# A two-layer decoder trunk: output-weight scaling moved to the gate, a reordered round robin, split epilogue buffers

**Profiler page.** One profiled execution on the slowest core, in us unless ns is written; L12 is line 12 of the kernel. 1 busy time (PEld: TensorE's weight loads), 2 busy tenths in 40 slices (PEclk: granted clock), 3 DMA queues, 4 the chain that ended last, 5 costly groups with the idle time before them and its releaser, 6 DMA issues.

```text
span 9937.9 us, 161109 instructions; the slowest of 8 cores (9839.8 to 9937.9 us)
## 1 busy us (share of the span) xinstructions
PE 6270.6 (63%) x37552; PEld 4059.5 (41%) x37552; DVE 4292.8 (43%) x15080; ACT 3712.6 (37%) x13667; POOL 1458.3 (15%) x3297
## 2 busy tenths in 40 slices
PE   0046566766767666666667666676676666676676
PEld 0024433444334443444434443344434443344433
DVE  0025454444534545354444545345453544435444
ACT  0013254233633346232542336333362325423264
POOL 1122101121012100121011210121001210112100
PEclk9978777877778777887778777787778877777766
DMA  9981011211121011210112111210112001121011
GB/s 92 106 112 35 18 48 56 73 31 35 43 81 39 27 47 56 85 35 18 48 56 73 31 35 43 77 43 27 47 56 85 31 22 43 60 73 31 26 43 60
DMA packets 584174, 508.55 MB, mean 51 GB/s; under 512 B 142583, under 2 KB 543991, under 8 KB 582906
## 3 DMA queue, kind: packets, MB, share of 16 engines
q1 hardware_dynamic: 442094, 434.24, 14.0%
q0 software_dynamic: 133488, 40.93, 6.4%
q10 hardware_dynamic: 7680, 23.07, 0.6%
HBM read 516.07 MB, written 64.00 MB: 58 GB/s over the span
## 4 chain that ended last, share of the span: by engine, by line
PE 49%; DVE 16%; issue 16%; ACT 10%; POOL 6%; DMA 1%; DVEq 1%; ACTq 0%; POOLq 0%; SPq 0%
PE bank L208 46%; PE bank L211 3%; POOL blk_sm L223 3%; DVE h_P L226 2%; ACT blk_f L214 2%; DVE blk_h L223 2%; DVE blk_f L218 2%; POOL ep_big L223 1%; ACT w L214 1%; ACT ep_big L214 1%; DVE blk_f L220 1%; ACT blk_h L214 1%; ACT L214 1%; DVE Sg_b L226 1%; ACT junk L214 1%
## 5 line engine op out<-in xcount | busy, mean ns | idle before, releaser
L208 PE MATMUL bank<-xT,Wh 128*128 128x512 bf16 x4608 | 1473.0, 489 | 27.5 <-DVE xT L232 18.3
L223 POOL TENSOR_TENSOR blk_sm<-blk_sm,mhalf 128x1 f32<-128x1 f32 x1024 | 560.6, 547 | 4850.2 <-DVE blk_sm L220 3108.2
L208 PE MATMUL bank<-blk_f 128*128 128x128 f32 x8704 | 1186.7, 286 | 41.1 <-DVE blk_f L223 33.2
L208 PEld LDWEIGHTS bank<-blk_f 128*128 128x128 f32 x8704 | 1088.0, 195 | 146.2 <-issue 82.6
L208 PE MATMUL bank<-Wh,xT 128*128 128x384 bf16 (+2 forms) x7168 | 1136.4, 316 | 7.4 <-DVE xT L232 7.2
L214 ACT ACTIVATE blk_f<-bank 128x128 f32<-128x128 f32 x2816 | 741.6, 281 | 954.5 <-PE bank L208 481.4
L211 PE MATMUL bank<-ident,xres 128*128 128x128 f32 x1024 | 201.4, 370 | 1170.2 <-DMA xres<-x 618.7
L214 ACT ACTIVATE w<-bank 128x128 f32<-128x128 f32 (+1 forms) x1504 | 564.9, 381 | 902.0 <-PE bank L208 687.3
L208 PEld LDWEIGHTS bank<-xT,Wh 128*128 128x128 bf16 x4608 | 538.6, 120 | 802.9 <-issue 546.0
L208 PEld LDWEIGHTS bank<-Wh,xT 128*128 128x128 bf16 x7168 | 654.2, 102 | 495.1 <-issue 154.8
L211 PEld LDWEIGHTS bank<-ident,xres 128*128 128x128 f32 x1024 | 178.0, 197 | 1197.8 <-issue 1197.5
(11 more groups left out here) (163 smaller groups left out, 10031.2 us busy)
## 6 DMA issues: line engine op xcount, KB each, us to landing
Wh<-wu_even SPq DMA_DIRECT2D x128, 1024.0 KB, 5.4
Wh<-wu_odd SPq DMA_DIRECT2D x128, 1024.0 KB, 5.4
woutq<-wo_even SPq DMA_DIRECT2D x32, 1024.0 KB, 8.9
Wh<-wg_bf SPq DMA_DIRECT2D x32, 1024.0 KB, 9.3
woutq<-wo_odd SPq DMA_DIRECT2D x32, 1024.0 KB, 9.8
wu_even<-w_in_even POOLq DMA_DIRECT2D x32, 512.0 KB, 64.4
wu_odd<-w_in_odd POOLq DMA_DIRECT2D x32, 512.0 KB, 36.2
xres<-x SPq DMA_DIRECT2D x8, 2048.0 KB, 7.7
```

The costliest lines, as they stand in the source:

```text
L208: P.add("pe", lambda e: e.matmul(out, lhsT=lhsT, rhs=rhs, start=start, stop=stop), r, w)
L223: P.add(eng, lambda e: e.tensor_tensor(out, in0, in1, op), r, w)
```

**Old kernel.**

- time, median of 2 runs: 10,096.1 us (10,049.3 to 10,142.9)
- the profiled execution's own time: 9,939.4 us
- its span, slowest core: 9,937.9 us
- TensorE matmul busy: 6,270.6 us (63%)
- VectorE busy: 4,292.8 us (43%)
- ScalarE busy: 3,712.6 us (37%)
- GpSimd busy: 1,458.3 us (15%)
- granted TensorE clock, by core: 0.784 to 0.793
- chain that ended last, by engine: PE 49%, DVE 16%, issue 16%, ACT 10%, POOL 6%
- GpSimd's DMA queue (all the casts): 133,488 packets, 40.93 MB
- ScalarE's DMA queue (outputs and scaled weights): 7,680 packets, 23.07 MB

**Computes.**

```python
def rms_norm(x, g):
    xf = x.astype(jnp.float32)
    y = xf * lax.rsqrt(jnp.mean(jnp.square(xf), axis=-1, keepdims=True) + NORM_EPS)
    return (y * g.astype(jnp.float32)).astype(x.dtype)

# even layer: short gated convolution (A) beside gated DeltaNet (B)
    proj = x @ w_in                                   # 1024 -> 8208
    y_a = b_a * causal_depthwise_conv(c_a * h_a, conv_a_w) * jax.nn.silu(z_a)
    qkv = jax.nn.silu(causal_depthwise_conv(qkv, conv_b_w))
...
    o = gated_delta_rule(q, k, v, g, beta)            # 8 heads of 128
    o = rms_norm(o, gdn_norm_g) * jax.nn.silu(z_b.reshape(bsz, s, h, GDN_HEAD_DIM))
    return jnp.concatenate([y_a, o.reshape(bsz, s, wg)], axis=-1) @ w_out

# odd layer: HGRN2 (C)
    o = hgrn2_recurrence(heads(q), heads(k), heads(i_in), heads(logf))   # 16 heads of 128
    o = rms_norm(o, hgrn_norm_g) * jax.nn.silu(heads(z))
    return o.reshape(bsz, s, HGRN_WIDTH) @ w_out

# after each layer
        x = layer_norm(DEEPNORM_ALPHA * x + s, ln_g[i], ln_b[i])
        gate = jax.nn.sigmoid((x @ w_pl_gate[i]).astype(jnp.float32))
        x = x + ((p[i] @ w_pl[i]).astype(jnp.float32) * gate).astype(x.dtype)
```

**Modification.** The casts of the output weights become plain casts, as for the other weights, and the gain is multiplied into the gate (`zfl` in `front_B`, `zs` in `unit_H`) from a broadcast tile `gb4`. In `unit_B`, `rr` now takes the next head's `front_B` first in each round and steps it twice. In the epilogue each block has its own statistics tiles, and the blocks alternate between the two halves of `ep_big`, in the layer norm and again in the gate.

```diff
@@ -264,7 +264,6 @@
     lbb = xres_f[:, 0:4096].rearrange("p (a d) -> p a d", a=2)
     nhoml = T("nhoml", [128, 2048])
     aab = T("aab", [128, 16])
-    gcol = T("gcol", [128, 2])
     cwr = yT_f[0:4, 0:4096]
     cw = T("cw", [128, 32, 4])
     P.add("sp", lambda e: [e.dma_start(out=xres_f[:, 0:4096],
@@ -274,12 +273,8 @@
                            e.dma_start(out=cwr[0:3, 0:1024], in_=cwa_d),
                            e.dma_start(out=cwr[0:4, 1024:4096], in_=cwb_d),
                            ], (), ["xres", "yT", "aab"], chan=c_const, ninc=5)
-    c_g = P.chan()
     nc_allow = nc.allow_non_contiguous_dma(reason="tiny per-partition vectors")
     nc_allow.__enter__()
-    P.add("sp", lambda e: [e.dma_start(out=gcol[:, 0:1], in_=gng_d.rearrange("a d -> d a")),
-                           e.dma_start(out=gcol[:, 1:2], in_=hng_d.rearrange("a d -> d a"))],
-          (), ["gcol"], chan=c_g, ninc=2)
     TTN("dve", lbb[:, 0, :], lbb[:, 1, :], lbb[:, 0, :], ALU.subtract, ["xres"], ["xres"])
     ACT(lbb[:, 1, :], lbb[:, 0, :], AF.Tanh, ["xres"], ["xres"], scale=0.5)
     TS("dve", nhoml[:], lbb[:, 1, :], 0.25, -0.25, ALU.mult, ALU.add, ["xres"], ["nhoml"])
@@ -320,37 +315,22 @@
 
     ep_big = T("ep_big", [128, 2, D])
     pst = T("pst", [128, NB, 256])
-    wst = ep_big
-    wstb = pst[:].rearrange("p b f -> p (b f)").bitcast(BF16).rearrange("p (a d) -> p a d", a=2)
-    c_wst = [P.chan(), P.chan()]
-    c_wsto = [P.chan(), P.chan()]
-
-    def prep_wout(layer):
-        src = woe_d if layer == 0 else woo_d
-        first = 8 if layer == 0 else 0
-        for i, kc in enumerate(range(first, 16)):
-            par = i % 2
-            DMA("sp", wst[:, par, :], src[kc * 128:(kc + 1) * 128, :], c_wst[par], [], [("ep", par)])
-            TS("dve", wstb[:, par, :], wst[:, par, :], gcol[:, layer:layer + 1], None, ALU.mult, None,
-               [("ep", par), "gcol"], [("pstb", par)])
-            DMA("act", wo_bf[layer][kc * 128:(kc + 1) * 128, :], wstb[:, par, :], c_wsto[par],
-                [("pstb", par)], [("wo", layer)])
-        P.add("dve", lambda e: e.tensor_copy(gcol[:, layer:layer + 1], gcol[:, layer:layer + 1]),
-              ["gcol"], [("ep", 0), ("ep", 1), ("pstb", 0), ("pstb", 1), "ep_tmp", "ep_tg", "pst", "gcol"])
-        if layer == 0:
-            cast_plain(wo_bf[0][0:1024], woe_d[0:1024], ("wo", 0), 2)
+    gb4 = [T("gb4_0", [128, NB, 128]), T("gb4_1", [128, NB, 128])]
+    c_gb = P.chan()
+    P.add("sp", lambda e: [e.dma_start(out=gb4[l][:, b, :], in_=(gng_d, hng_d)[l][0].partition_broadcast(128))
+                           for l in range(2) for b in range(NB)], (), ["gb4"], chan=c_gb, ninc=2 * NB)
 
     cast_unit(0, 0)
     cast_plain(wba_bf, wie_d[:, 8192:8208], "wba", 1)
     for u in range(1, 16):
         cast_unit(0, u)
-    prep_wout(0)
+    cast_plain(wo_bf[0], woe_d, ("wo", 0), 4)
     cast_plain(wg_bf[0], wg_d[0], ("wg", 0), 2)
     cast_plain(wpl_bf[0], wpl_d[0], ("wpl", 0), 1)
     if n_layers > 1:
         for u in range(16):
             cast_unit(1, u)
-        prep_wout(1)
+        cast_plain(wo_bf[1], woo_d, ("wo", 1), 4)
         cast_plain(wg_bf[1], wg_d[1], ("wg", 1), 2)
         cast_plain(wpl_bf[1], wpl_d[1], ("wpl", 1), 1)
 
@@ -405,11 +385,9 @@
             CP("act" if c % 2 == 0 else "dve", xT[:, c, :], banks[b_][:], [bk(b_)], ["xT"])
 
     def epilogue(layer, t):
-        tmp = ep_big[:, 0, :]
-        tg = ep_big[:, 1, :]
-        st6 = T("ep_st6", [128, 2, 6])
-        mv = T("ep_mv", [128, 2])
-        rs = T("ep_rs", [128, 2])
+        st6s = [T("ep_st6_%d" % b, [128, 2, 6]) for b in range(NB)]
+        mvs = [T("ep_mv_%d" % b, [128, 2]) for b in range(NB)]
+        rss = [T("ep_rs_%d" % b, [128, 2]) for b in range(NB)]
         DMA("sp", wpl[:], wpl_bf[layer].rearrange("(c p) n -> p c n", p=128), c_wplc, [("wpl", layer)], ["wpl"])
         DMA("sp", pst[:], p_d[layer, t * TT:(t + 1) * TT, :].rearrange("(b p) f -> p b f", p=128), c_p, [], ["pst"])
         wov = wo_bf[layer].rearrange("(c p) n -> p c n", p=128)
@@ -427,16 +405,19 @@
                 STT(xres[:, b, q * 256:(q + 1) * 256], xres[:, b, q * 256:(q + 1) * 256], ALPHA, banks[bn][:, 0:256],
                     ALU.mult, ALU.add, ["xres", ("xres_b", b), bk(bn)], [("xres_b", b)])
         for b in range(NB):
+            st6, mv, rs = st6s[b], mvs[b], rss[b]
+            tmp, tk = ep_big[:, b % 2, :], ("epb", b % 2)
             for n in range(2):
-                P.add("dve", lambda e, n=n, b=b: e.bn_stats(out=st6[:, n, :], in_=xres[:, b, n * 512:(n + 1) * 512]),
-                      [("xres_b", b)], ["ep_st6"])
-            P.add("dve", lambda e: e.bn_aggr(out=mv[:], in_=st6[:].rearrange("p a s -> p (a s)")), ["ep_st6"], ["ep_mv"])
-            TS("dve", rs[:, 0:1], mv[:, 1:2], LN_EPS, None, ALU.add, None, ["ep_mv"], ["ep_rs"])
-            TTN("pool", rs[:, 0:1], rs[:, 0:1], mhalf[:], ALU.pow, ["ep_rs", "mhalf"], ["ep_rs"])
-            STT(rs[:, 1:2], mv[:, 0:1], -1.0, rs[:, 0:1], ALU.mult, ALU.mult, ["ep_mv", "ep_rs"], ["ep_rs2"])
-            ACT(tmp, xres[:, b, :], AF.Identity, [("xres_b", b), "ep_rs", "ep_rs2"], ["ep_tmp"], scale=rs[:, 0:1], bias=rs[:, 1:2])
-            TTN("pool", tmp, tmp, lnp[:, 0, :], ALU.mult, ["ep_tmp", "lnp"], ["ep_tmp"])
-            TTN("dve", xres[:, b, :], tmp, lnp[:, 1, :], ALU.add, ["ep_tmp", "lnp"], [("xres_b", b)])
+                P.add("dve", lambda e, n=n, b=b, st6=st6: e.bn_stats(out=st6[:, n, :], in_=xres[:, b, n * 512:(n + 1) * 512]),
+                      [("xres_b", b)], [("ep_st6", b)])
+            P.add("dve", lambda e, st6=st6, mv=mv: e.bn_aggr(out=mv[:], in_=st6[:].rearrange("p a s -> p (a s)")),
+                  [("ep_st6", b)], [("ep_mv", b)])
+            TS("dve", rs[:, 0:1], mv[:, 1:2], LN_EPS, None, ALU.add, None, [("ep_mv", b)], [("ep_rs", b)])
+            TTN("pool", rs[:, 0:1], rs[:, 0:1], mhalf[:], ALU.pow, [("ep_rs", b), "mhalf"], [("ep_rs", b)])
+            STT(rs[:, 1:2], mv[:, 0:1], -1.0, rs[:, 0:1], ALU.mult, ALU.mult, [("ep_mv", b), ("ep_rs", b)], [("ep_rs2", b)])
+            ACT(tmp, xres[:, b, :], AF.Identity, [("xres_b", b), ("ep_rs", b), ("ep_rs2", b)], [tk], scale=rs[:, 0:1], bias=rs[:, 1:2])
+            TTN("pool", tmp, tmp, lnp[:, 0, :], ALU.mult, [tk, "lnp"], [tk])
+            TTN("dve", xres[:, b, :], tmp, lnp[:, 1, :], ALU.add, [tk, "lnp"], [("xres_b", b)])
         for c in range(8):
             b_ = 4 + c % 4
             for b in range(NB):
@@ -458,6 +439,7 @@
             return wgv[c // 4][:, (c % 4) * 1024 + n * 512:(c % 4) * 1024 + (n + 1) * 512]
 
         for b in range(NB):
+            tg, tgk = ep_big[:, b % 2, :], ("epb", b % 2)
             for n in range(2):
                 for c in range(8):
                     MM(banks[n][:], xT[:, c, b * 128:(b + 1) * 128], wgs(c, n), ["xT", ("Wh", 0), ("Wh", 1)], [bk(n)],
@@ -465,12 +447,12 @@
                 for c in range(2):
                     MM(banks[2 + n][:], pT[:, c, b * 128:(b + 1) * 128], wpl[:, c, n * 512:(n + 1) * 512],
                        ["pT", "wpl"], [bk(2 + n)], start=(c == 0), stop=(c == 1))
-                ACT(tg[:, n * 512:(n + 1) * 512], banks[n][:], AF.Tanh, [bk(n)], ["ep_tg"], scale=0.5)
+                ACT(tg[:, n * 512:(n + 1) * 512], banks[n][:], AF.Tanh, [bk(n)], [tgk], scale=0.5)
                 STT(tg[:, n * 512:(n + 1) * 512], tg[:, n * 512:(n + 1) * 512], 1.0, banks[2 + n][:],
-                    ALU.add, ALU.mult, ["ep_tg", bk(2 + n)], ["ep_tg"])
-            STT(xres[:, b, :], tg, 0.5, xres[:, b, :], ALU.mult, ALU.add, ["ep_tg", ("xres_b", b)], [("xres_b", b)])
-        P.add("dve", lambda e: e.tensor_copy(mv[:, 0:1], mv[:, 0:1]),
-              [("xres_b", b) for b in range(NB)] + ["ep_mv"], ["xres", "ep_mv"])
+                    ALU.add, ALU.mult, [tgk, bk(2 + n)], [tgk])
+            STT(xres[:, b, :], tg, 0.5, xres[:, b, :], ALU.mult, ALU.add, [tgk, ("xres_b", b)], [("xres_b", b)])
+        P.add("dve", lambda e: e.tensor_copy(mvs[0][:, 0:1], mvs[0][:, 0:1]),
+              [("xres_b", b) for b in range(NB)] + [("ep_mv", 0)], ["xres", ("ep_mv", 0)])
 
     def conv_diag(g, ntap, scale):
         dg = T("diag", [128, 4, 128], BF16)
@@ -544,12 +526,14 @@
         ACT(egl[:], egl[:], AF.Exp, ["g_egl"], ["g_egl"])
         ACT(el[:], glp, AF.Exp, [bk(3)], ["g_el"])
 
-    def rr(gens):
+    def rr(gens, fast=None):
         gens = [g_ for g_ in gens if g_ is not None]
         while gens:
             for g_ in list(gens):
                 try:
                     next(g_)
+                    if g_ is fast:
+                        next(g_)
                 except StopIteration:
                     gens.remove(g_)
 
@@ -590,6 +574,7 @@
             yield
         ACT(zbs, zbv, AF.Tanh, [bk(3)], [zname], scale=0.5)
         STT(zfl[:], zfl[:], 1.0, banks[3][:], ALU.add, ALU.mult, [zname, bk(3)], [zname])
+        TTN("dve", zfl[:], zfl[:], gb4[0][:].rearrange("p b n -> p (b n)"), ALU.mult, [zname, "gb4"], [zname])
```

(3 more changed lines are left out.)

**Predicted.** Bounds: GpSimd's weight casts at the start, TensorE's idle time in delta-rule heads. Terms -130 - 365 + 19 + 50 - 15 = -441 us, shaded to -400, gave 9,690 us, range 9,450 to 9,900.

**Effect.** The kernel now needs 0.98% more time.

The changed kernel takes 10,131.4 us in the median of 27 runs (10,012.6 to 10,310.4), the kernel before 10,049.2 us in the median of 26 (9,916.3 to 10,196.6). The ratio is 1.0098, with a 95% interval of 1.0058 to 1.0139: about 1% slower, where 4% faster was forecast. Some executions of either kernel are slower because the cores of a die are granted a lower clock; the ratio leaves them out and the two medians do not, so it isn't exactly the quotient of the medians.

The account below looks back on a forecast made before the run.

Parts of the forecast that it names:

- two of three projections fill the idle time, 6.5 us a head, 365 us: Delta-rule heads: the next head's projections fill 6.5 of 16 us TensorE idle, in 56 heads, saving 365 us.
- the last levels lose filler: End of a delta-rule head's solve: moved work no longer fills gaps there; taken as inside the 6.5 us, no separate size.
- The strongest counter-case in the prediction: Delta-rule heads: front's copies and tanh, bunched ahead of blocks, lengthen early chain about 4 us; about 10,250 us; slower 0.04.
- the lower clock of the gap (0.52 and 0.63): Delta-rule heads: part of the moved work meets clock 0.52 and 0.63 against 0.80; taken as inside the 6.5 us.
- The gain multiply: Even layer's gate on VectorE: 64 added multiplies of 0.6 us, 38 us, half counted, adding 19 us.
- The odd layer's multiplies: Odd layer: 512 small added gain multiplies of about 0.25 us, 128 us, of which 50 us counted as added.
- The start: Before the first tile's convolutions: without staging, GpSimd's casts at 9.8 us per MB end sooner, saving 130 us.
- The epilogue: Layer norm and gate with split buffers: layer norm gains nothing, gate may give 15 us.
- the gate part: Gate in the epilogue with alternating buffers: may give 15 us.

**Why the prediction was wrong.**

**The main cause.** Each delta-rule head with a next head interleaved got 3.0 us longer (60.7 to 63.7 us; 140 us over the eight tiles). The next head's input copies, gate operations and convolution now stand ahead of the blocks' dependent steps on engines that go in order, and the granted clock there fell from 0.99 to 0.60. With the next head's front put first only while it projects, and its copies, gate and convolution left behind the blocks, a head took 58.8 us and the kernel 0.987 of the time before (0.977 to 0.996); the whole new order with everything else of the change gave 1.010. The new order put alone into the kernel before cost 1.3 of the 3.0 us. The other 1.7 came with the added gain multiply, which stands in the gate that was moved ahead; at the end of the front it cost 1.0 us less.

**The failed step: "two of three projections fill the idle time, 6.5 us a head, 365 us".** The filling happened: the products after which a block's solve can be prepared ended 3.5 us earlier (25.9 to 22.4 us). But the prediction moved only the projections in its sum, while the new order moves the whole generator. It treated the later work as "the last levels lose filler", inside the 6.5. In fact that filler had been cheap where it was: before, the solve from its first to its last level took 22.2 us with the twelve convolution matmuls in it; after, without them, 21.7. Taken out, they gave back 0.5 us and cost about 5 us ahead of the solve (they start from 27.1 to 32.1 us after the last state update of the head before; from 25 to 33 us the granted clock was 0.60). The strongest counter-case in the prediction named just this, front operations bunched ahead of the blocks, and gave it 4 us a head; the measured loss is 3.0.

**The clock was read as a small correction.** The prediction set the lower clock of the gap (0.52 and 0.63) against the moved work and put it inside the 6.5 us. What it missed is what the moved work had done for its successors: 16 projection matmuls in one dense stretch had stood just ahead of the solve, where the clock was 0.99; with them moved it was 0.60. Eight matmuls whose result nobody reads, put into TensorE's wait of 4.35 us ahead of the convolution, brought it back to 0.98 and shortened a head by 2.0 of the 3.0 us lost. So about two thirds of the loss is what the clock gives back; the last third stays at nearly full clock.

**The gain multiply** was put at 19 us in all in the even layer, by its own 0.6 us. It measures 0.69 us, but it stood in front of VectorE's first block operation, on which TensorE waits. In the new order it cost 10.2 us a tile, some 80 us in eight tiles: heads 1 to 7 take 426.6 us with the new order alone and 436.8 with the whole change, whose other parts don't touch the heads. With the multiply at the end of the front 6.0 of those 10.2 went away. In the old order it cost about 3 to 5 us a tile.

**The odd layer's multiplies** were put at 50 us. The fifteen heads take 359.7 us against 359.0: 0.65 us a tile, 5 us in all. The multiplies take 0.29 us each, but VectorE was busy only 190.4 us in 360 of this layer (177.9 before), so most of them fit into its idle time.

**The start** was put at 130 us and gave 28. GpSimd was past its casts 56 us earlier, not 130. The 9.8 us for each MB written was right at the end (9.9 us for a unit, 544.00 to 553.87) and wrong as a mean over the start: 47.2 MB were issued in 554 us, 11.7 us for each, and one gap between issues alone is 65 us. And the prediction stopped at the point where GpSimd lets VectorE go: it did not ask what the first weight load behind it meets. That was the tail of the casts and a wait of 38.5 us, where the kernel before waits 9.1.

**The epilogue** was judged rightly in the layer norm, and the gate part gave about half of what was put on it. The layer norm takes 24.4 and 24.6 us before, 24.6 and 24.6 after: ScalarE waited 892.0 us for VectorE's statistics before and 885.0 after, since VectorE still does a block's add ahead of the next block's statistics. The gate part gave 0.3 and 0.8 us a tile, 8 us in all against 15 forecast.

What stays open: the interplay of the order and the multiply beyond the multiply's place (4.2 us a tile) was only located, inside the solve, and not explained. The copies, the gate and the convolution were only moved together, so it isn't shown what each of them costs ahead of the blocks. That the start's DMA tail gives back half of its gain was read from the trace and not tested.

**What to carry to other kernels.**

When generators are interleaved on in-order engines, moving one forward moves all its steps: price each step by where it lands, and move only those that meet idle time. Work between the steps of a chain that is waiting anyway is nearly free; the same work ahead of the chain is paid for. Here the convolution cost 0.5 us among the levels of the solve and about 5 us ahead of them. Before taking a dense run of matmuls away from a place, look at the granted clock of what follows it, since that run may be what pays for it.

**What was not expected of the hardware.**

Adding matmuls made a stage faster: with eight 128x512 matmuls more per head on TensorE, heads 1 to 7 went from 436.8 to 424.9 us a tile, and 8 convolution matmuls behind them from 3.57 to 1.89 us. The kernel as a whole stood at 1.002 of the time before with them (0.996 to 1.008) and at 1.010 without (1.006 to 1.014); the intervals overlap, so it is the stage times that show the gain. In one head of the changed kernel the granted clock was 0.50, its lower level of 1.2 GHz, from 1982.5 to 1996.0 us: TensorE worked there in short bursts and waited 4.35 us once. In a head with the added matmuls, which began at 1989.79 us, it was 0.50 up to 1991.7 us and 1.00 from 1992 us on.

The Trainium skill ("TensorE: Matmul & The Clock Gate", Part 1: The HAM clock gate) describes the gate as following TensorE's recent activity and switching between 1.2 and 2.4 GHz. The added matmuls bear that out: nothing but TensorE's own activity was added there.
